# Moving one of seven products by one place in TensorE's order, in the gate/up pairs and in the mixing

**Trace summary.** The page is one execution under the profiler, slowest core; times in us unless marked ns, Lnnn a source line. Parts: engine busy times, 40 slices in busy tenths (PEclk is TensorE's granted clock), DMA queues, the critical chain, the costliest instruction groups (busy, mean ns, idle before and its releaser), DMA issues.

```text
span 1032.5 us, 21444 instructions
## 1 busy us (share of the span) xinstructions
PE 1004.0 (97%) x8352; PEld 994.8 (96%) x8352; DVE 816.9 (79%) x1223; ACT 542.7 (53%) x890; POOL 477.5 (46%) x361
## 2 busy tenths in 40 slices
PE   8999999999999997999999999998999999999997
PEld 7989999999999997999999998998999999999996
DVE  6988877888764889979889748799888788877276
ACT  4655526644553476656464543565553464546335
POOL 4424353334437374756566377244335433534620
PEclk9999999999999999999999999999999999999998
DMA  9223333334247012333333373102434333432402
GB/s 260 70 84 96 110 102 104 103 96 130 86 121 204 22 43 67 91 110 98 112 99 97 89 202 88 43 22 82 119 88 123 92 108 88 124 104 83 142 21 84
DMA packets 196474, 103.36 MB, mean 100 GB/s; under 512 B 5828, under 2 KB 194900, under 8 KB 196365
## 3 DMA queue, kind: packets, MB, share of 16 engines
q1 hardware_dynamic: 196291, 101.86, 34.1%
q10 hardware_dynamic: 82, 0.12, 0.1%
HBM read 99.74 MB, written 2.48 MB: 99 GB/s over the span
## 4 chain that ended last, share of the span: by engine, by line
PE 50%; DVE 6%; issue 2%; POOL 1%; ACT 1%; DMA 0%; DVEq 0%
PE ps L1974 15%; PE ps L1975 15%; PE ps L1976 15%; PE ps L1994 1%; PE ps L1997 1%; PE ps L1995 1%; POOL second_lo L760 1%; DVE wl L1388 1%; PE ps L2118 1%; DVE x L1757 0%; DVE ps L1359 0%; DVE wl L1383 0%; PE ps L2500 0%; DVE ymix L1825 0%; PE ps L2097 0%
## 5 line engine op out<-in xcount | busy, mean ns | idle before, releaser
L773 POOL TENSOR_TENSOR wl<-raw,wh 128x512 fp32r<-128x512 f32 (+1 forms) x228 | 304.7, 1364 | 409.7 <-DVE raw L1377 373.9
L869 ACT ACTIVATE wh<-raw 128x1024 fp32r<-128x1024 f32 (+3 forms) x179 | 217.2, 1219 | 123.5 <-DMA raw<-in_ffn_wd_dram 52.5
L1974 PE MATMUL ps<-xh,wh 128*128 128x260 f32 x776 | 220.4, 284 | 9.5 <-DVE temps L1845 3.9
L1975 PE MATMUL ps<-xl,wh 128*128 128x260 f32 x776 | 219.5, 283 | 0.0
L1976 PE MATMUL ps<-xh,wl 128*128 128x260 f32 x776 | 218.9, 282 | 0.0
L1974 PE MATMUL ps<-form_hi,wh 128*128 128x260 f32 x640 | 181.2, 283 | 3.6 <-DVE wl L1383 2.3
L1975 PE MATMUL ps<-form_lo,wh 128*128 128x260 f32 x640 | 181.1, 283 | 0.0
L1976 PE MATMUL ps<-form_hi,wl 128*128 128x260 f32 x640 | 180.9, 283 | 0.0
L1974 PEld LDWEIGHTS ps<-xh,wh 128*128 128x128 f32 x776 | 145.8, 188 | 11.3 <-issue 9.0
L1976 PEld LDWEIGHTS ps<-xh,wl 128*128 128x128 f32 x776 | 146.5, 189 | 0.0
L1975 PEld LDWEIGHTS ps<-xl,wh 128*128 128x128 f32 x776 | 146.2, 188 | 0.0
(11 more groups left out here) (326 smaller groups left out, 2479.9 us busy)
## 6 DMA issues: line engine op xcount, KB each, us to landing
raw<-in_ffn_wg_dram SPq DMA_DIRECT2D x80, 256.0 KB, 3.3
raw<-in_w_in_dram SPq DMA_DIRECT2D x60, 256.0 KB, 3.1
b<-in_ffn_wu_dram SPq DMA_DIRECT2D x40, 256.0 KB, 3.5
raw<-in_ffn_wu_dram SPq DMA_DIRECT2D x40, 256.0 KB, 3.1
raw<-in_ffn_wd_dram SPq DMA_DIRECT2D x14, 512.0 KB, 5.1
raw<-in_ffn_wd_dram SPq DMA_DIRECT2D x24, 256.0 KB, 3.3
b<-in_w_in_dram SPq DMA_DIRECT2D x20, 256.0 KB, 3.4
raw<-in_ffn_wd_dram SPq DMA_DIRECT2D x24, 192.0 KB, 2.9
```

Of the source, the lines that this page charges most:

```text
L773: nc.gpsimd.tensor_tensor(slots(wl_slot, s, n, p), slots(raw_slot, s, n, p), slots(wh_slot, s, n, p).bitcast(F32), ALU.subtract).then_inc( ...
L869: return nc.scalar.activation(out, in_, ACT.Copy)
L1974: mm(out, hi, vh, start=start and n == 1, stop=False, skip_group_check=more)
L1975: mm(out, hi, vl, start=False, stop=False, skip_group_check=more)
```

**Timings so far.**

- median of 3 runs: 1036.14 us (1034.76 to 1038.63)
- profiled execution: 1034.28 us, span 1032.5 us
- TensorE matmul busy: 1004.0 us, 97% of the span
- VectorE busy: 816.9 us, 79%
- ScalarE busy: 542.7 us, 53%
- GpSimd busy: 477.5 us, 46%
- mean DMA rate: 100 GB/s
- granted TensorE clock: 0.997

**Reference program.**

```python
D_FF = ((8 * D_MODEL // 3 + 127) // 128) * 128          # 2816
def swiglu(x, wg, wu, wd):
    hid = silu(einsum('btd,df->btf', x, wg)) * einsum('btd,df->btf', x, wu)
    return einsum('btf,fd->btd', hid, wd)

def hybrid_layer(x, ...):
    x = layer_norm(ALPHA * x + 0.5 * swiglu(x, ffn1_wg, ffn1_wu, ffn1_wd), ln1_g, ln1_b)
    z = einsum('btd,de->bte', x, w_in)
    c_g, b_g, h, p, g_a, g_p = split(z, SPLITS)
    u = c_g * h
    y_a = b_g * short_conv(concat(conv_state, u), conv_w)
    q = multiscale_pool(concat(pool_state, p))          # windows 2, 4, 8, 16
    y_p = blockdiag(q, pool_w) * pool_scale
    m = sigmoid(g_a) * y_a + sigmoid(g_p) * y_p
    x = layer_norm(ALPHA * x + einsum('btd,de->bte', m, w_out), ln2_g, ln2_b)
    x = layer_norm(ALPHA * x + 0.5 * swiglu(x, ffn2_wg, ffn2_wu, ffn2_wd), ln3_g, ln3_b)
```

**Modification.** Between two gate/up pairs, and between any two pairs of the mixing, Q4 of the pair before is issued behind P6 of this pair instead of ahead of it. The list of counts follows, and in ScalarE's program the copy of P6 (`keep(first_u, ...)`) moves ahead of the second gate of the pair before. VectorE's and GpSimd's programs stay as they are, and so does everything at pairs of w_down.

```diff
+        def fourth_later(p):
+            return p > 1 and UNITS[p][0] == "up" and UNITS[p - 1][0] == "up"
+
+        def fourth_first(p):
+            return p > 1 and not first_down(p) and not fourth_later(p)
...
                 counted(n, "Q5", p)
-                if p > 1 and not first_down(p):
+                if fourth_first(p):
                     counted(n, "Q4", p - 1)
                 counted(n, "P6", p)
+                if fourth_later(p):
+                    counted(n, "Q4", p - 1)
...
                     counted(MIXING, "Q5", p)
+                    counted(MIXING, "P6", p)
                     if p > 1:
                         counted(MIXING, "Q4", p - 1)
-                    counted(MIXING, "P6", p)
...
                     keep(first_q, z_bank, "Q5", q_taken)
+                    if fourth_later(p):
+                        keep(first_u, x_bank, "P6", u_taken)
                     if was[0] == "up":
                         second_gate(p - 1)
...
                         hid_up(was[1], p % 2)
-                    keep(first_u, x_bank, "P6", u_taken)
+                    if not fourth_later(p):
+                        keep(first_u, x_bank, "P6", u_taken)
...
                 keep(first_q, z_bank, "Q5", q_taken)
                 if p > 1:
+                    keep(first_u, x_bank, "P6", u_taken)
                     mixed_first(p - 1)
                 if p == 1:
                     round_q(0)
+                    keep(first_u, x_bank, "P6", u_taken)
                 elif p < MU:
                     round_thirteen(MIXING, p + 1)
                 else:
                     round_chunk(("out", 1))
-                keep(first_u, x_bank, "P6", u_taken)
...
                     half_product("Q5", "T1", p, z_bank)
-                    if p > 1 and not first_down(p):
+                    if fourth_first(p):
                         fourth(p - 1)
...
                     half_product("P6", "T2", p, x_bank, start=False)
+                    if fourth_later(p):
+                        fourth(p - 1)
...
                     half_product("Q5", "T1", p, z_bank)
-                    if p > 1:
-                        fourth(p - 1)
-
...
                     half_product("P6", "T2", p, x_bank, start=False)
+                    if p > 1:
+                        fourth(p - 1)
```

**Predicted.** TensorE was taken to bound the kernel, busy 1004 of 1032.5 us. From 1036.1 us, 3.6 more at second pairs, 1.5 less for short waits and 1.0 more for new waits gave 1039.2 us, range 1033.5 to 1045.5.

**Effect.** Slower: a run takes 0.6% more time than it did.

The changed kernel takes 1042.27 us (median of 4 runs, 1041.80 to 1043.26) against 1035.72 us for the kernel before (now median of 4 runs, 1034.76 to 1038.63): ratio 1.006, 95% interval 1.0038 to 1.0082. It is slower by 6.5 us. The profiled execution took 1041.8 us with a span of 1040.0 us, 7.5 us more than before.

A forecast was written before the change was run, and what follows sets the result against it.

The forecast's parts named there:

- no more than 7.7 us can be had: TensorE's waits for VectorE's sum: 3.9 us in the mixing and 3.8 us between gate and up pairs, 0.7% in all.
- The long waits are those of the second pair of each stage: Second pairs, mixing and both networks: T2 product waits for sum and lower parts, three times about 1.2 us, 3.6 us more.
- The three short waits of the mixing: In the mixing, the three shorter waits of the T4 product for the sum, 1.5 us, should mostly go.
- What hangs on the T4 product comes 1.43 us later: T4 of the next pair but one, second gate and closing operations come later; a few new waits, about 1 us.
- the operation that closes a gate: Closing operation, such as at 448.06 us: estimated to end about 1.2 us before its bank is needed, so just reaching.
- The likeliest class: Whole kernel's time within 0.5% of before, chance 0.72, against faster 0.08 and slower 0.20.

**Why the prediction was right in its direction and range, and wrong in two of its steps.**

**The main cause.** The T4 product (Q4 in the code) of a pair now runs behind the T2 product (P6) of the next one. That makes it end 1.43 us later, and the sum T4 of the next pair is written over its weights, so VectorE has to wait for it: 23.5 us of idle time in the mixing in place of 6.8 us. All that VectorE has to do for a pair must follow and be done by the third product of the next one. For that the new order leaves five products, 7.2 us, where the old one left six, 8.6 us. The chains that end in a wait run 7.5 to 8.9 us, as long as before the change (7.3 to 9.0 us). Four pairs of the mixing (4, 8, 9, 15) therefore wait 0.96, 0.95, 0.48 and 1.92 us for the lower parts of T2. That the late T4 product is the cause of these waits, and not the early T2 product, was shown by putting three pairs each back in the old order: those one ahead of the waits brought 1042.3 down to 1039.1 us and took the waits of pairs 4 and 8 away, those with the waits in them came to 1041.4 us and made the waits 0.4 us longer. With the whole mixing put back the kernel took 1034.8 us against 1035.6 us for the kernel before beside it, so that nothing of the loss lies in the networks. Of the 7.9 us by which the mixing grew, these waits with those at the pooling products, less the short waits that went, make 3.7 us. The wait at pair 2 adds 1.0 us by another way: there the T2 product needs the lower parts, which VectorE makes behind the sum that the T4 product waited for.

Point by point:

- *TensorE bounds the kernel, so that only its waits count, and no more than 7.7 us can be had.* Right. The waits of the mixing grew from 5.7 to 10.4 us and the stretch by 7.9 us, so that waits are the larger part of it; the rest is in the last two points.
- *The long waits are those of the second pair of each stage, and there the T2 product waits for the sum and the lower parts, 1.2 us more each, 3.6 us in all.* Right for the mixing: the wait went from 2.37 to 3.41 us, 1.04 us more. Wrong for both networks, and this step failed: there the 1.89 us belong to pair 3, where VectorE makes the lower parts first (L1388), then a lower part of the hidden sums, and the sum last (L1479). In the first network of the kernel before:

```profile
60.62 1.99 DVE L1388 TENSOR_TENSOR wl<-raw,wh 128x1024 fp32r<-128x1024 f32 x1
...
63.76 0.41 DVE L1479 TENSOR_TENSOR temps<-temps,ps 128x260 f32<-128x260 f32 x1
64.32 0.36 PE L1974 MATMUL ps<-xh,wh 128*128 128x260 f32 x1 [1.89 <-DVE temps L1479]
```

The moved T2 product needs only the first of these and waits 0.87 us. I had taken the place of the wait from the program of pair 2 without looking at the trace there. In return the later T4 product of pair 2 makes the first product of pair 3 wait 0.98 us (the kernel before had no wait there), so a network comes out all but even. The term should have been 1.0 us and not 3.6.
- *The three short waits of the mixing, 1.5 us, go.* Right by name: no T4 product of the mixing waits for a sum any more. Two of the three (pairs 5 and 16) are gone, and the third (pair 15, 0.93 us) came back as a wait of 1.92 us for the lower parts.
- *What hangs on the T4 product comes 1.43 us later and makes a few new waits, about 1 us.* The mechanism was right and the size was not; this is the main cause, and it was the term to work out. I judged it by the operation that closes a gate (1.2 us to spare) and not by the chain that ends in the lower parts of T2. The waits for those at pairs 4, 8, 9 and 15 are 4.3 us, and the pooling products wait 0.9 us more. The trace of the kernel before has VectorE wait 1.66 us for a T4 product at 455.62 us, and that row was in front of me; what it should have led to is the count of what follows it, product by product.
- *Not foreseen, the clock:* behind the wait at pair 2 TensorE fell to its lower level, and the T2 product took 2.77 us in place of 1.43: 1.3 us of the difference between the two traces. It isn't shown that the longer wait is the reason: a kernel that had only pair 2 put back waited 2.35 us there, no longer than the kernel before (2.37 us), and its product lost the clock as well.
- *Not foreseen, the spread of small losses:* some 1.9 us of the 7.9 us are left by subtraction (7.9 less 4.7 of waits and 1.3). Eleven places where TensorE goes on 0.1 to 0.3 us late, too short for the list of waits, make about 2.1 us. They are there in the changed kernel and in one that has five pairs put back, and gone with the whole mixing put back, so they belong to the moved order; what each of them waits for wasn't followed further.

The sum, 1036.1 + 3.6 - 1.5 + 1.0 = 1039.2 us, came to 3.1 us below the measured 1042.3. That it lies inside the range is in part luck: an overestimate of 2.6 us at the networks made up for a part of what was missing in the mixing. The likeliest class was given as no difference beyond 0.5%; the measured 0.6% (0.38 to 0.82%) lies on the slow side of that line.

**What to carry to other kernels.**

When a consumer is moved back by one place to give its own input more time, count what waits for its end as well: here one product later for TensorE was 1.43 us less for everything that VectorE does between the end of that product and the next thing that needs it. To price it, take the time to spare of each use in the trace of before, and subtract: the new wait was 1.43 - 0.33 us less the old spare time, within 0.11 us in all four pairs. That was worked out when both traces were known. Used ahead of a run it was good for two pairs and missed the third: the wait at pair 15, with the pair ahead of it put back, came to 1.47 us where the rule gave 0.49, because VectorE's work, once shifted, met GpSimd's and got 1.0 us longer. And find from the timeline, not from the program, at which pair a wait stands before a price is put on swapping what it waits for.

**What the runs showed of the hardware that I had not expected.**

**A lower clock stood behind a short wait.** All four traces of kernels in which TensorE waited about 3.4 us at pair 2 of the mixing show it (granted clock 0.79 to 0.89 from 404 to 420 us). Of four kernels that waited 2.35 to 2.37 us there, two show 0.89 and two, the kernel before among them, 1.00, though those with only pair 2 or the whole mixing put back have the same work up to that wait. Behind the wait at pair 15, of up to 2.60 us, no trace shows it (granted clock 1.00 from 544 to 556 us). At the lower level the matmuls follow each other every 0.21 to 0.22 us in place of 0.12: that is the lower of the clock's two levels, 1.2 GHz in place of 2.4. The Trainium skill, "TensorE: Matmul & The Clock Gate", section "What's actually happening", says that a gate sets the clock by how busy TensorE has been of late and knows two levels, full and half; the granted clock of 0.50 from 412 to 414 us in the kernel with pairs 3, 7 and 14 put back, and of 1.00 from 420 to 544 us, agrees with the two levels, and the fall behind a wait agrees with the first. It adds, of the change to full speed, that its point varies from run to run; the runs here show such a variation in the fall, which came in two kernels of four.

**VectorE's instructions doubled behind a GpSimd instruction that had started first.** The same instruction on 512 columns took 1.85 us at 473.58 us and 0.75 us at 475.61 us; GpSimd's three subtractions ran from 471.07 to 474.88 us, over the first and not the second. At pair 15, where the kernel with 3, 7 and 14 put back reached its work sooner, two instructions took 1.76 and 1.72 us in place of 0.83 and 0.68, and though the sum T4 got shorter (0.69 us in place of 1.63), two thirds of the 1.43 us that had been won were lost. To lie within GpSimd's work is not enough. VectorE and GpSimd (POOL) in that kernel, and last in the changed kernel:

```profile
545.63 1.29 POOL L785 TENSOR_TENSOR wl<-raw,wh 128x512 fp32r<-128x512 f32 x1
545.72 1.76 DVE L1908 SCALAR_TENSOR_TENSOR yp<-yp,par,temps 128x520 f32<-128x520 f32 x1
```

```profile
549.20 0.83 DVE L1903 SCALAR_TENSOR_TENSOR yp<-yp,par,temps 128x520 f32<-128x520 f32 x1
549.43 1.75 POOL L783 TENSOR_TENSOR wl<-raw,wh 128x512 fp32r<-128x512 f32 x1
```

Where GpSimd's subtraction started first, VectorE's instruction was the long one; where VectorE's did, GpSimd's subtraction took 1.75 us in place of 1.29. The Trainium skill, "SBUF — State Buffer", section "🔬 SBUF: two separate sides", has VectorE, when both its operands lie in SBUF, and GpSimd share a pair of ports of which one of them holds the whole while the other is blocked. The rows fit that: each of the three long instructions of VectorE ended 0.54 to 0.56 us after the GpSimd subtraction that had begun at the same time as it or up to 0.1 us earlier. That GpSimd is the cause was read from the order and overlap of instructions alone; no run took it away.
